# Two-layer streaming encoder on eight cores: the order of the pieces changed in layer 0, at the border of the layers, in the groups of layer 1 and at the end

## The chip, the cores and the metric

One Trainium2 chip, one program on its 8 cores. Each core works for itself on its share of the batch and never waits for another. The time is that of the slowest core, in device microseconds (us). Engines: PE (TensorE, matmuls), DVE (VectorE), ACT (ScalarE), POOL (GpSimd), and SP, which issues most transfers.

## The reference

```python
def layer0(x, caches):                       # attention and spatial gate, one input projection
    z = rmsnorm(x, g0) @ w_in                # 1024 -> 7 x 512: q k v g_a u_b v_b g_b
    o = diff_attn(q, k_all, v_all)           # 4 heads, two softmax maps each, causal in chunks of 64
    out_a = rmsnorm(o, subln) * 0.8 * silu(g_a)
    zu = gelu(u_b)
    zv = layernorm(gelu(v_b))                # per group of 128; the "values"
    out_b = zu * (tril(w_s) @ zv + b_s) * silu(g_b)
    return x + concat(out_a, out_b) @ w_out  # also k, v and zv of the sample
def layer1(x, state):                        # convolution module
    a, b, g = rmsnorm(x, g1) @ w_in          # 1024 -> 3 x 1024
    u = a * sigmoid(b)
    c = depthwise_conv31(concat(state, u)) + b_dw
    c = silu(layernorm(c)) * silu(g)
    return x + c @ w_out, last 30 rows of u  # the "states"
y = rmsnorm(layer1(layer0(x)), final_g)
# a core: 2 prompts of 2048 rows (of 16) and one running stream of 16 rows (of 8)
```

## The kernel before, in words

A core's rows are cut into 33 tiles: 32 of 128 rows and one of 16 rows (the sample, n=4). A function of plain Python, `work_order()`, writes one list of pieces `(kind, n, x)`. The program of every engine walks this same list and emits its own instructions of each piece, so the list alone sets each engine's order. Engines are in-order queues; between them stand semaphores (`at.wait_ge`). An instruction that waits holds all behind it on its engine, and nothing is reordered at run time.

**Layer 0.** While the queries of tile n are worked through (`QK`: scores on PE and exponentials on ACT, line L936; `PV`: products with the values, L793), the list `beside` is spread over the slots of that tile. It holds the projections of tile n+1 (`K` L710, `V` L693, `Q`, and `G0` to `G4` for the gates), the end of tile n-1 (`POST`, `FIN`, `FINb`: its normalised heads, `om`; `OT`: their transposes; `O`: two halves of the output product, PE L805, added to the input by DVE at L1156), and the input norm of tile n+2:

- `A0`: squares on ACT, then `rstd` on POOL (L1263, L1265).
- `A0c`: DVE scales the input, `xs = x * rstd` (L1015).
- `A0b`: PE transposes `xs` (L699), DVE multiplies it into `xnT` (L1021), which the projections read.

The values of the spatial gate go through `G2c`: sums on DVE (L1097, L1099, L1102) in turn with GpSimd's square, mean and variance (L1292 to L1300), then `G2d` (DVE L1107, GpSimd L1304 and L1306) and `ZV` (cast on DVE, L1235). `G1b` (L1090) and `G3` (L1087) are the other gate's DVE work. `V` of the next tile writes PSUM bank pB, which the second `O` add reads. ACT's copies of keys and values go through a buffer T, whose next copy (L917) waits until the transfers `ko`, `vo` out of it have landed.

**Last tile of layer 0** (n=32): `beside` is another list, with the norms of layer 1's first groups (`N1L` load, `N1` norm, `NB` transposes), the state loads (`CW`) and layer 1's input weights.

**Layer 1** works in 9 groups of up to 512 rows (group 0 is the sample and one tile, group 4 has three tiles) of 8 channel steps. A step is `PB`, `PA`, `PG` (three products, L819, banks pA, pB, pS), `u` written to `u_scr` (SP L1466) and loaded back shifted (`U`, SP L1478, 8 loads), and three steps later the convolution `CV` (32 matmuls, L831) and `ST` (row sums, L839 and L843). After its last step a group's chain over channels follows, spread over the next group's steps: `P2S`, `P2R` (reciprocal, DVE L1192), `P2A` (DVE L1199, L1202), `P2C` (ACT L997), `P2B` (DVE L1208, gives `yb`), and then the output: `XT` loads the layer's input, `TL(g,(i,j))` is half j of the output product of tile i (8 matmuls, PE L862, added by DVE L1222), `TF` its final norm (ACT L1004, POOL L1385, L1387), `TFb` the scaling and the write of y (DVE L1230). `TRU` transposes the 30 kept rows of `u` at the end of a sequence (PE L852, DVE L1213, `cst`). `WO1` loads layer 1's output weights in four parts (POOL L1367), `PASS2` the constants of the second pass (`idf` among them).

In the loop over steps, `tails` are the `TL` pieces due in this step, `late` says at which step after a group's start each piece is due, and `scaled_later` holds `TFb` pieces:

```python
        out.extend(norms[:half])
        if c != 7:
            tail(tails)
        out.append(("PG", g, c))
```

Of the kernel before, what the change touches and what calls it, by code (L numbers as in the profile page):

```python
# [138 lines left out]
def work_order():  # L139
# [88 lines left out]
    def tail(tails):  # L228
        if tails:
            out.append(tails.pop(0))  # L230
            _, g, (i, j) = out[-1]
            if j == 0 and scaled_later:
                out.append(scaled_later.pop(0))
            if j == 1:
                out.append(("TF", g, i))
                scaled_later.append(("TFb", g, i))

    for s, (g, c) in enumerate(steps):
# [1371 lines left out]
```

## Time and profile before

| what | us |
|---|---|
| three runs, median (lowest to highest) | 1844.19 (1839.82 to 1844.44) |
| the profiled execution, whole | 1842.2 |
| its slowest core (3), first to last instruction | 1840.6 |
| the other cores' spans | 1819.8 to 1840.3 |
| PE busy on core 3 | 1549.8 (84%) |
| DVE, ACT, POOL busy | 896.5 (49%), 900.1 (49%), 578.3 (31%) |
| mean granted PE clock, all cores | 0.942 to 0.946 |

The rows further down are of core 3. Times of rows are us from the start of its span. "Idle before" in brackets is how long the engine had stood still before the row's first instruction, and the arrow names what ended that wait. `xN` counts instructions that one row sums up.

### The profile page before, as it was taken

The numbers are of one execution on the slowest core, as the hardware profiler recorded it, in microseconds if no ns is written. First come the engines' busy times: TensorE is split into PE (matmuls) and PEld (weight loads), VectorE is DVE, ScalarE is ACT, GpSimd is POOL, SyncE is SP. The second block draws the span as 40 slices with busy tenths as digits, with TensorE's granted clock in tenths as the row PEclk, the third lists the DMA queues.
The fourth block names the chain that finished last, engine by engine and source line by source line (L and its number), as shares of the span: only waits on it lengthen the run. The fifth ranks groups of instructions, "written<-read, shape, count | busy, mean of one in ns | idle before, by whom it ended". The sixth has DMA issues, their size and how long they took to land.

```text
span 1840.6 us, 39640 instructions; the slowest of 8 cores (1819.8 to 1840.6 us)
## 1 busy us (share of the span) xinstructions
PE 1549.8 (84%) x13476; PEld 908.8 (49%) x13476; DVE 896.5 (49%) x1808; ACT 900.1 (49%) x1852; POOL 578.3 (31%) x805
## 2 busy tenths in 40 slices
PE   2568888788999878899899774899999899999974
PEld 1344656465676545566566553344444444444431
DVE  1265565454544665564545440135464553636465
ACT  1235355556677445466577551335354353544442
POOL 2256454444434554454434460001001010011001
PEclk9789999899999989999999976899999999999998
DMA  7926113233221212212121145545545464554423
GB/s 151 164 58 95 59 52 91 53 81 76 53 70 36 70 35 70 70 36 70 36 70 36 62 94 84 122 118 145 145 130 159 135 153 137 142 161 129 135 80 126
DMA packets 129638, 174.27 MB, mean 95 GB/s; under 512 B 35106, under 2 KB 94806, under 8 KB 129442
## 3 DMA queue, kind: packets, MB, share of 16 engines
q1 hardware_dynamic: 106834, 132.74, 25.7%
q0 software_dynamic: 22608, 39.01, 11.2%
q8 instruction: 112, 1.84, 0.4%
q14 instruction: 84, 0.69, 0.1%
HBM read 133.77 MB, written 60.01 MB: 105 GB/s over the span
## 4 chain that ended last, share of the span: by engine, by line
PE 53%; DMA 11%; DVE 10%; issue 8%; POOL 8%; ACT 6%; SPq 2%; DVEq 1%; another core or an unknown queue 0%; ACTq 0%; POOLq 0%
PE pS L831 6%; PE pA L819 5%; PE pB L819 5%; PE pS L819 5%; PE pO L793 4%; PE pB L693 4%; PE pA L693 4%; PE pM L862 3%; DMA x_scr<-xg 3%; DMA w<-w_in 3%; DMA vo<-T 3%; PE pT L862 2%; PE pS L772 2%; PE pT_ L699 2%; PE pA L710 2%
## 5 line engine op out<-in xcount | busy, mean ns | idle before, releaser
L936 ACT ACTIVATE PT<-pS 128x512 bf16<-128x512 f32 (+2 forms) x390 | 213.9, 573 | 135.5 <-PE pS L772 134.8
L693 PE MATMUL pB<-w,xnT 128*128 128x512 bf16 x640 | 156.9, 389 | 10.6 <-DMA w<-w_in 8.7
L693 PE MATMUL pA<-w,xnT 128*128 128x512 bf16 x640 | 154.3, 385 | 10.7 <-DMA w<-w_in 8.5
L936 ACT ACTIVATE PT<-pM 128x512 bf16<-128x512 f32 (+1 forms) x194 | 111.5, 575 | 90.9 <-PE pM L772 90.8
L831 PE MATMUL pS<-U,cw 128*32 128x512 bf16 (+3 forms) x2560 | 128.9, 344 | 28.8 <-DMA U<-u_scr 22.9
L793 PE MATMUL pO<-VA,PT 128*128 128x130 bf16 x2176 | 146.7, 222 | 2.3 <-ACT PT L936 2.3
L772 PE MATMUL pS<-qT,KT 128*128 128x256 bf16 x726 | 133.6, 278 | 9.3 <-ACT PT L936 9.0
L1385 POOL TENSOR_SCALAR stt<-stt 128x1 f32<-128x1 f32 (+1 forms) x33 | 7.0, 214 | 425.4 <-ACT junk L1004 425.4
L699 PE MATMUL pT_<-idb,xs 128*128 128x128 bf16 x528 | 45.6, 237 | 111.8 <-DVE xs L1015 100.6
L793 PEld LDWEIGHTS pO<-VA,PT 128*128 128x128 bf16 x2176 | 135.8, 99 | 6.2 <-issue 2.7
L968 ACT ACTIVATE SG<-pS 128x512 bf16<-128x512 f32 (+2 forms) x72 | 39.4, 547 | 154.6 <-PE pS L819 147.2
L1182 DVE SCALAR_TENSOR_TENSOR u<-tb,pB 128x512 bf16<-128x512 f32 (+2 forms) x72 | 45.3, 629 | 123.8 <-PE pB L819 99.1
L699 PEld LDWEIGHTS pT_<-idb,xs 128*128 128x128 bf16 x528 | 36.4, 105 | 133.2 <-issue 128.1
L831 PEld LDWEIGHTS pS<-U,cw 128*32 128x32 bf16 x2560 | 56.9, 98 | 88.9 <-issue 47.0
L693 PEld LDWEIGHTS pB<-w,xnT 128*128 128x128 bf16 x640 | 61.8, 100 | 74.2 <-issue 19.0
L819 PE MATMUL pA<-XN,w1a 128*128 128x512 bf16 (+2 forms) x432 | 96.5, 369 | 0.6 <-ACT tb L962 0.5
L693 PEld LDWEIGHTS pA<-w,xnT 128*128 128x128 bf16 x640 | 61.0, 99 | 72.0 <-issue 15.7
L819 PE MATMUL pS<-XN,w1a 128*128 128x512 bf16 (+2 forms) x432 | 93.2, 359 | 0.5 <-ACT SG L968 0.5
L819 PE MATMUL pB<-XN,w1a 128*128 128x512 bf16 (+2 forms) x432 | 93.0, 359 | 0.0
L862 PE MATMUL pM<-wo,yb 128*128 128x512 bf16 (+1 forms) x264 | 69.1, 409 | 27.8 <-DVE yb L1208 26.9
L772 PEld LDWEIGHTS pS<-qT,KT 128*128 128x128 bf16 x726 | 67.5, 100 | 45.3 <-issue 18.2
L1289 POOL TENSOR_TENSOR T<-T 128x512 f32<-128x512 f32 x66 | 85.7, 1299 | 9.8
(195 smaller groups left out, 3237.3 us busy)
## 6 DMA issues: line engine op xcount, KB each, us to landing
U<-u_scr SPq DMA_DIRECT2D x224, 135.0 KB, 3.2
x_scr<-xg SPq DMA_DIRECT2D x33, 512.0 KB, 2.8
x1n<-x_scr SPq DMA_DIRECT2D x33, 512.0 KB, 5.1
xg<-x SPq DMA_DIRECT2D x32, 512.0 KB, 3.9
xt<-x_scr POOLq DMA_DIRECT2D x32, 512.0 KB, 7.1
y<-xt SPq DMA_DIRECT2D x32, 512.0 KB, 3.1
ko<-T SPq DMA_DIRECT2D x32, 256.0 KB, 4.3
vo<-T SPq DMA_DIRECT2D x32, 256.0 KB, 4.3
```

Source lines behind the costliest of these rows:

```text
L693: mm = pe.matmul(bank[b][:, :], input_of(piece[1])[:, dt, :], w0[:, j, dt, :], start=dt == 0, stop=dt == 7)
L699: tr = pe.transpose(pT_[:, a * 128 : (a + 1) * 128], source[:, a * 128 : (a + 1) * 128], idb[:, :])
L710: mm = pe.matmul(bank[b][:, h * 128 : (h + 1) * 128], w0[:, j, dt, h * 128 : (h + 1) * 128], input_of(piece[1])[:, dt, :], start=dt == 0, ...
L772: mm = pe.matmul(sc[:, j - j0, :, :], keys[:, h, s * 128 : (s + 1) * 128], qT[:, n % 2, h, :, 0:w], start=j < near_j, stop=j < near_j or j ...
L793: mm = pe.matmul(bank[b][0:w, c * 130 : (c + 1) * 130], PT[:, p, k, o : o + w], values[:, key_slot(n, j), x, :], start=q == 0 and k == 0 a ...
L819: mm = pe.matmul(bank[b][:, 0:Tn], wv, XN[:, n % 2, dt, 0:Tn], start=dt == 0, stop=dt == 7)
L831: mm = pe.matmul(bank[b][32 * q : 32 * q + 32, c0 : c0 + w], cw[:, x, q, r, :], U4[:, s % 3, q, first + 4 * r : first + 4 * r + w], start= ...
L862: mm = pe.matmul(bank[b][0:w, :], yb[:, n % 2, ct, offset_of(n, i) : offset_of(n, i) + w], wo1[:, j, ct, :], start=ct == 0, stop=ct == 7)
L936: act.activation(out=PT[:, p % NPT, k, 0:e], in_=bank[b][:, 0:e], func=AF.Exp, scale=0.125).then_inc(out[b], 1)
L968: act.activation(out=SG[:, n % 2, x, 0:Tn], in_=bank["pS0"][:, 0:Tn], func=AF.Silu).then_inc(out["pS0"], 1)
L1182: dve.scalar_tensor_tensor(u[:, s % 3, 0:Tn], tb[:, x % 2, 0:Tn], 1.0, bank["pB"][:, 0:Tn], ALU.add, ALU.mult).then_inc(out["pB"], 1)
L1289: pool.tensor_tensor(T[:, tb_, :], T[:, tb_, :], T[:, ta, :], ALU.mult).then_inc(poly, 1)
```

## The change

Only the list's order changes, and with it one wait and the order of SP's first loads. No arithmetic changes.

- **A.** In every layer-0 tile `A0c` of tile n+2 stands ahead of `G2c` and `G1b` of tile n+1 instead of behind them.
- **B.** The last tile's `beside` is written anew: the first norms stand behind `G4b`, the output products `O` of tile 31 earlier, most `NB` later.
- **C.** `WO1` moves from steps 4, 6, 8, 9 of layer 1 to steps 8, 10, 11, 12, and each part also waits for that step's `PB`.
- **D.** Output products: none ahead of `PG` in a group's first step, eight of them over the keys 8 to 11 instead of 8 to 10, and `TFb` of a tile behind the next tile's second half instead of its first.
- **E.** `TRU` of a sequence's end goes from its group's last step to step 3 of the next group.
- **F.** The written-out end: the reciprocal of the last group ahead of the second output product of group 7, `TRU(8)` behind the last `P2B`, `XT(7,3)` earlier.
- **G.** SP issues the first two loads of x ahead of five small ones. In both kernels GpSimd issues the first weight loads only after these have landed.

```diff
         if n > 0:
             beside.append(("O", n - 1, 0))
-        if n + 1 < NT:
-            beside.extend([("G2c", n + 1, 0), ("G1b", n + 1, 0)])
         if n + 2 < NT:
             beside.append(("A0c", n + 2, 0))
         if n + 1 < NT:
-            beside.extend([("G3", n + 1, 0), ("G2d", n + 1, 0)])
+            beside.extend([("G2c", n + 1, 0), ("G1b", n + 1, 0), ("G3", n + 1, 0), ("G2d", n + 1, 0)])
...
         if n == NT - 1:
-            beside = [("PREP", 0, 0), ("N1L", 0, 0), ("N1L", 0, 1), ("POST", n - 1, 3), ("FIN", n - 1, 0), ("FINb", n - 1, 0)]
-            beside.extend([("CW", 0, 0), ("N1", 0, 0), ("N1L", 1, 0), ("N1", 0, 1), ("N1L", 1, 1), ("OT", n - 1, 0), ("G4", n, 0), ("G4b", n, 0)])
...
+            beside = [("PREP", 0, 0), ("N1L", 0, 0), ("N1L", 0, 1), ("POST", n - 1, 3), ("FIN", n - 1, 0), ("CW", 0, 0), ("FINb", n - 1, 0), ("OT", n - 1, 0), ("G4", n, 0), ("G4b", n, 0)]
+            beside.extend([("N1", 0, 0), ("N1L", 1, 0), ("O", n - 1, 0), ("N1", 0, 1), ("N1L", 1, 1), ("NB", 0, 0), ("W1B", 0, 0), ("CW", 0, 1), ("O", n - 1, 1), ("N1", 1, 0), ("N1L", 1, 2), ("NB", 0, 1)])
...
-    closing = {0: [("ONES", 0, 0)], 1: [("FINb", last, 0)], 3: [("OT", last, 0)], 4: [("O", last, 0), ("O", last, 1), ("WO1", 0, 0)], 6: [("PASS2", 0, 0), ("WO1", 1, 0)], 8: [("WO1", 2, 0)], 9: [("WO1", 3, 0)]}
+    closing = {0: [("ONES", 0, 0)], 1: [("FINb", last, 0)], 3: [("OT", last, 0)], 4: [("O", last, 0), ("O", last, 1)], 6: [("PASS2", 0, 0)]}
+    closing.update((s, [("WO1", k, s)]) for k, s in enumerate((8, 10, 11, 12)))
...
-        8: [("P2C", 7), ("P2B", 6), ("P2B", 7), ("XT", 1), ("TL", (0, 0)), ("TL", (0, 1)), ("XT", 2)],
-        9: [("TL", (1, 0)), ("TL", (1, 1)), ("XT", 3), ("TL", (2, 0))],
-        10: [("TL", (2, 1)), ("TL", (3, 0)), ("TL", (3, 1))],
+        8: [("P2C", 7), ("P2B", 6), ("P2B", 7), ("XT", 1), ("TL", (0, 0)), ("XT", 2)],
+        9: [("TL", (0, 1)), ("TL", (1, 0)), ("XT", 3)],
+        10: [("TL", (1, 1)), ("TL", (2, 0)), ("TL", (2, 1))],
+        11: [("TL", (3, 0)), ("TL", (3, 1))],
...
-            if j == 0 and scaled_later:
-                out.append(scaled_later.pop(0))
             if j == 1:
+                if scaled_later:
+                    out.append(scaled_later.pop(0))
                 out.append(("TF", g, i))
                 scaled_later.append(("TFb", g, i))
...
-        if c != 7:
+        if 0 < c < 7:
             tail(tails)
         out.append(("PG", g, c))
...
-        if c == 7 and ends_sequence(g) and g < NG - 1:
-            out.extend([("TRU", g, 0), ("TRU", g, 1)])
+        if c == 3 and g > 0 and ends_sequence(g - 1):
+            out.extend([("TRU", g - 1, 0), ("TRU", g - 1, 1)])
...
-    out.extend([("CV", e, 5), ("ST", e, 4), ("P2C", p, 7), ("P2B", p, 6), ("P2B", p, 7), ("CV", e, 6), ("ST", e, 5), ("XT", p, 1), ("XT", p, 2), ("CV", e, 7), ("ST", e, 6)])
+    out.extend([("P2C", p, 7), ("P2B", p, 6), ("CV", e, 5), ("ST", e, 4), ("P2B", p, 7), ("CV", e, 6), ("ST", e, 5), ("XT", p, 1), ("XT", p, 2), ("CV", e, 7), ("ST", e, 6)])
     tails = [("TL", p, (i, j)) for i in range(len(tiles_of(p))) for j in range(2)]
     tail(tails)
-    out.extend([("ST", e, 7), ("P2S", e, 0)])
-    tail(tails)
-    out.extend([("TRU", e, 0), ("XT", p, 3), ("TRU", e, 1)])
+    out.extend([("ST", e, 7), ("P2S", e, 0), ("XT", p, 3)])
     tail(tails)
     out.append(("P2R", e, 0))
+    tail(tails)
...
-    out.extend([("XT", e, 2), ("XT", e, 3)])
+    out.extend([("TRU", e, 0), ("TRU", e, 1), ("XT", e, 2), scaled_later.pop(0), ("XT", e, 3)])
...
                 at.wait_ge(*complete("O", NT - 1, 1))
+                at.wait_ge(*complete("PB", x // 8, x % 8))
```

In the changed kernel the lines behind the first edits stand two lines earlier (L1015 is L1013, L862 is L860).

DVE in one layer-0 tile (n=18), from the last head's scaling on. Before, the values' statistics (L1097 to L1102) and `ZU` stand ahead of the input scaling `xs`:

```order
L1128 RECIPROCAL stt<-pO 128x2
L1138 TENSOR_SCALAR T<-pO,stt 128x128
L1140 SCALAR_TENSOR_TENSOR T<-pO,stt,T 128x128
L1097 TENSOR_REDUCE stt<-T 128x4
L1099 TENSOR_REDUCE stt<-T 128x4
L1102 SCALAR_TENSOR_TENSOR stt<-stt 128x4
L1090 SCALAR_TENSOR_TENSOR ZU<-T 128x512
L1015 TENSOR_SCALAR xs<-xg,stt 128x1024
L1087 SCALAR_TENSOR_TENSOR SGB<-T,pA 128x512
L1107 TENSOR_SCALAR T<-T,stt 128x128 x4
L1021 TENSOR_TENSOR xnT<-pT_,cols 128x1024
L1235 CAST ZVB<-T 128x512
```

The same place of the changed kernel:

```order
L1126 RECIPROCAL stt<-pO 128x2
L1136 TENSOR_SCALAR T<-pO,stt 128x128
L1138 SCALAR_TENSOR_TENSOR T<-pO,stt,T 128x128
L1013 TENSOR_SCALAR xs<-xg,stt 128x1024
L1095 TENSOR_REDUCE stt<-T 128x4
L1097 TENSOR_REDUCE stt<-T 128x4
L1100 SCALAR_TENSOR_TENSOR stt<-stt 128x4
L1088 SCALAR_TENSOR_TENSOR ZU<-T 128x512
L1085 SCALAR_TENSOR_TENSOR SGB<-T,pA 128x512
L1105 TENSOR_SCALAR T<-T,stt 128x128 x4
L1019 TENSOR_TENSOR xnT<-pT_,cols 128x1024
L1233 CAST ZVB<-T 128x512
```

`xs` has moved ahead of four instructions; nothing else has moved.

PE at the first output product of a group of layer 1 (`pM<-wo,yb`). Before, it stands between the second and the third product of the group's first step:

```order
L819 MATMUL pA<-XN,w1a 128x512 x8
L819 MATMUL pB<-XN,w1a 128x512 x8
L862 MATMUL pM<-wo,yb 128x512 x8
L819 MATMUL pS<-XN,w1a 128x512 x8
L862 MATMUL pT<-wo,yb 128x512 x8
L831 MATMUL pS<-U,cw 32x512 x32
```

The same place of the changed kernel:

```order
L817 MATMUL pB<-XN,w1a 128x512 x8
L817 MATMUL pS<-XN,w1a 128x512 x8
L860 MATMUL pM<-wo,yb 128x512 x8
L829 MATMUL pS<-U,cw 32x512 x32
L837 MATMUL pO<-yb,onesb 128x512
L841 MATMUL pO<-ysq,onesb 128x512
L817 MATMUL pA<-XN,w1a 128x512 x8
L817 MATMUL pB<-XN,w1a 128x512 x8
L860 MATMUL pT<-wo,yb 128x512 x8
```

The third product (`pS<-XN`) now stands ahead of the first output product, and the second output product has gone to the next step.

DVE near the end, around the reciprocal of the last group (`mr<-mr`). Before, it stands behind three output adds (L1222), a `TFb` and the states' copy (`cst`):

```order
L1188 SCALAR_TENSOR_TENSOR mr<-pO,mr 128x512
L1222 TENSOR_TENSOR xt<-xt,pT 128x512
L1213 TENSOR_SCALAR cst<-pM 30x512 x2
L1222 TENSOR_TENSOR xt<-xt,pM 128x512
L1230 SCALAR_TENSOR_TENSOR xt<-xt,stt,fgb 128x1024
L1192 RECIPROCAL mr<-mr 128x512
```

The same place of the changed kernel:

```order
L1220 TENSOR_TENSOR xt<-xt,pM 128x512
L1186 SCALAR_TENSOR_TENSOR mr<-pO,mr 128x512
L1220 TENSOR_TENSOR xt<-xt,pT 128x512
L1228 SCALAR_TENSOR_TENSOR xt<-xt,stt,fgb 128x1024
L1190 RECIPROCAL mr<-mr 128x512
L1220 TENSOR_TENSOR xt<-xt,pM 128x512
```

Between the variance (`mr<-pO,mr`) and the reciprocal one add and one `TFb` are left; `cst` and one add are gone from there.

## Rows read from the trace of the kernel before

**Rows 1.** Two stretches: window, us, busy time per engine (instructions), granted PE clock, DMA share, GB/s.
```profile
602.00:1045.00 443.00, 393.41 (x3613) 263.98 (x3614) 246.75 (x590) 260.23 (x588) 208.65 (x254) 0.97 0.17 54
1160.00:1740.00 580.00, 555.32 (x4265) 252.68 (x4264) 275.04 (x389) 264.34 (x442) 56.08 (x132) 0.98 0.53 141
```

**Rows 2.** PE's waits: line, releaser, us in total, times, longest.
```profile
PE pT_ L699 <- DVE xs L1015: 100.6, 33, 15.1
PE pM L862 <- DVE yb L1208: 26.9, 8, 10.8
```

**Rows 3.** Timeline of POOL, DVE and PE in tile 18 of layer 0: start, duration.
```profile
648.67 0.55 POOL L1265 TENSOR_TENSOR stt<-stt,nhalf 128x1 f32<-128x1 f32 x1
...
652.85 0.67 DVE L1097 TENSOR_REDUCE stt<-T 128x4 f32<-128x512 f32 x1
...
655.34 0.75 DVE L1015 TENSOR_SCALAR xs<-xg,stt 128x1024 bf16<-128x1024 f32 x1
...
656.34 1.01 PE L699 MATMUL pT_<-idb,xs 128*128 128x128 bf16 x8 [3.63 <-DVE xs L1015]
...
661.46 0.68 DVE L1156 TENSOR_TENSOR xg<-xg,pB 128x512 f32<-128x512 f32 x1
...
663.73 1.89 PE L693 MATMUL pB<-w,xnT 128*128 128x512 bf16 x8
```

**Rows 4.** Timeline in tile 30: the same add and the next `V` product.
```profile
1016.64 0.68 DVE L1156 TENSOR_TENSOR xg<-xg,pB 128x512 f32<-128x512 f32 x1
...
1018.23 1.89 PE L693 MATMUL pB<-w,xnT 128*128 128x512 bf16 x8
```

**Rows 5.** ACT's waits for the values' transfer out of buffer T.
```profile
ACT T L917 <- DMA vo<-T: 25.0, 12, 5.6
```

**Rows 6.** POOL's power for the values, all tiles: ns min/median/max, first and last start.
```profile
L1300 POOL TENSOR_TENSOR stt<-stt,nhalf x33: 1041/1352/1553, 71.7 to 1042.5; 128x4 f32<-128x4 f32 x33
```

**Rows 7.** Timeline of POOL and PE at the last layer-0 tile.
```profile
1055.62 2.33 POOL L1351 TENSOR_TENSOR cw<-blk,wsh 128x256 bf16<-128x256 f32 x4
1056.02 1.01 PE L699 MATMUL pT_<-idb,om 128*128 128x128 bf16 x8 [7.80 <-POOL om L1324]
...
1060.88 0.59 PE L772 MATMUL pM<-qT,KT 128*128 128x256 bf16 x2 [3.43 <-ACT PT L936]
...
1063.24 0.59 PE L744 MATMUL pT<-ZVB,wmT 128*128 128x128 bf16 x4 [1.77 <-DVE oT L1151]
```

**Rows 8.** Timeline of SP, POOL and PE at the start of layer 1.
```profile
1116.40 5.06 SPq L1478 DMA_DIRECT2D U<-u_scr  x8
1117.04 2.97 POOL L1367 DMA_DIRECT2D wo<-w_out  x4 [12.53 <-PE pA L805]
...
1133.85 1.27 PE L831 MATMUL pS<-U,cw 128*32 128x16 bf16 x64 [14.35 <-DMA U<-u_scr]
...
1156.81 1.01 PE L852 MATMUL pM<-idf,uo 128*16 128x128 f32 x4 [7.07 <-DMA idf<-c_idf]
```

**Rows 9.** DMA issues of `U`, whole span: count, KB each, median us to landing.
```profile
U<-u_scr SPq DMA_DIRECT2D x224, 135.0 KB, 3.2
```

**Rows 10.** PE timeline: first output product of a middle group; states of group 4.
```profile
1375.35 3.47 PE L862 MATMUL pM<-wo,yb 128*128 128x512 bf16 x8 [2.33 <-DVE yb L1208]
...
1446.37 0.60 PE L852 MATMUL pM<-idf,uo 128*30 128x128 f32 x4 [3.49 <-DVE cst L1213]
```

**Rows 11.** Timeline at the end: ACT's standard deviation, DVE's reciprocal, PE's first product after it.
```profile
1778.05 0.70 ACT L989 ACTIVATE mr<-mr,stt 128x512 f32<-128x512 f32 x1
...
1784.33 1.28 DVE L1230 SCALAR_TENSOR_TENSOR xt<-xt,stt,fgb 128x1024 f32<-128x1024 f32 x1
1785.53 3.34 DVE L1192 RECIPROCAL mr<-mr 128x512 f32<-128x512 f32 x1
...
1811.83 3.57 PE L862 MATMUL pM<-wo,yb 128*128 128x512 bf16 x8 [10.76 <-DVE yb L1208]
```

**Rows 12.** SP's timeline at the start: its issue of the loads of x.
```profile
3.35 0.90 SPq L1397 DMA_DIRECT2D xg<-x  x2
```

More of the change, by code:

```diff
@@ L191, in work_order @@
         if n == NT - 1:
-            beside = [("PREP", 0, 0), ("N1L", 0, 0), ("N1L", 0, 1), ("POST", n - 1, 3), ("FIN", n - 1, 0), ("FINb", n - 1, 0)]
-            beside.extend([("CW", 0, 0), ("N1", 0, 0), ("N1L", 1, 0), ("N1", 0, 1), ("N1L", 1, 1), ("OT", n - 1, 0), ("G4", n, 0), ("G4b", n, 0)])
-            beside.extend([("NB", 0, 0), ("W1B", 0, 0), ("CW", 0, 1), ("N1", 1, 0), ("N1L", 1, 2), ("NB", 0, 1), ("O", n - 1, 0), ("CW", 0, 2), ("N1", 1, 1)])
-            beside.extend([("N1L", 1, 3), ("NB", 1, 0), ("O", n - 1, 1), ("CW", 0, 3), ("N1", 1, 2), ("NB", 1, 1), ("CW", 0, 4), ("N1", 1, 3), ("NB", 1, 2)])
+            beside = [("PREP", 0, 0), ("N1L", 0, 0), ("N1L", 0, 1), ("POST", n - 1, 3), ("FIN", n - 1, 0), ("CW", 0, 0), ("FINb", n - 1, 0), ("OT", n - 1, 0), ("G4", n, 0), ("G4b", n, 0)]
+            beside.extend([("N1", 0, 0), ("N1L", 1, 0), ("O", n - 1, 0), ("N1", 0, 1), ("N1L", 1, 1), ("NB", 0, 0), ("W1B", 0, 0), ("CW", 0, 1), ("O", n - 1, 1), ("N1", 1, 0), ("N1L", 1, 2), ("NB", 0, 1)])
+            beside.extend([("CW", 0, 2), ("N1", 1, 1), ("N1L", 1, 3), ("NB", 1, 0), ("CW", 0, 3), ("N1", 1, 2), ("NB", 1, 1), ("CW", 0, 4), ("N1", 1, 3), ("NB", 1, 2)])
             beside.extend([("CW", 0, 5), ("CW", 0, 6), ("CW", 0, 7), ("NB", 1, 3)])
@@ L1390, in sync_program @@
         at = Seen(sp)
+        for n in range(2):
+            sp.dma_start(out=xg[:, n, :], in_=x_d.ap()[0, rows_of(n), :]).then_inc(x_in[n], 16)
         sp.dma_start(out=rbt[:, :], in_=rb_d.ap()).then_inc(rb_in, 16)
@@ L1395, in sync_program @@
         sp.dma_start(out=cols[:, :, :], in_=cols_d.ap()).then_inc(cols_in, 16)
-        for n in range(2):
-            sp.dma_start(out=xg[:, n, :], in_=x_d.ap()[0, rows_of(n), :]).then_inc(x_in[n], 16)
         sp.dma_start(out=wst[:, :, :], in_=ws_d.ap().rearrange("g i j -> i g j")).then_inc(ws_in, 16)
```

## The prediction

> **What bounds the kernel now.** I read the table of busy time by stretches first. In layer 1's steady part PE is busy 555 of 580 us, at a granted clock of 0.98 [rows 1]: little is to be had there but waits. In the second half of layer 0 it is busy 393 of 443 us, so 50 us in some fifteen tiles are waits. The list of PE's waits names them: the transposes of the scaled input (L699) wait 100.6 us for DVE's `xs`, once in each tile, 15.1 of it at the start [rows 2]. The second entry is the output product waiting for `yb`, 26.9 us in 8 places, 10.8 of it at the end. The change goes at both, and at waits around the border of the layers.
>
> The sum is made against the profiled execution (1842.2 us); the median of the runs is 2 us above it, which is less than the 0.3% (5.5 us) that a measurement of this kernel can tell from no change.
>
> **A, `xs` ahead of the statistics (30 tiles).** Nothing is added or removed; DVE's 0.75 us for `xs` changes places. In tile 18 the input's rstd is ready at 648.67 + 0.55 = 649.22, the statistics begin at 652.85, and `xs` at 655.34 [rows 3]. With `xs` first it begins at 652.85, 2.5 us earlier, against PE's wait of 3.63. So the wait does not vanish (1.1 is left), and more important, what is late next is another chain: statistics, GpSimd's power, centring, gain and offset, the cast, and then the second output add, which must read bank pB before the next `V` product writes it. That add ends at 661.46 + 0.68 = 662.14 and `V` starts at 663.73: a slack of 1.59 us, not 3.63. In tile 30 it is 1018.23 - 1017.32 = 0.91 [rows 4]. I took this slack in all 30 tiles (0.15 to 2.93 us); the smaller of wait and slack sums to 32 us, 1.07 a tile. Against it stands that the statistics themselves now begin behind `xs`. Of the 0.75 us DVE waited 0.23 anyway for GpSimd's square, so the chain comes 0.5 us later, 15 us over 30 tiles where nothing else covers it. In 12 tiles ACT waits for the transfer of the values out of T (25.0 us) [rows 5]; there the tile's period is set by that transfer, neither gain nor delay counts. Both ends: where the delay counts fully and 12 tiles give nothing, 18 x (1.07 - 0.5) = 10 us; where it is hidden by what DVE now waits less, 32 us; a little more than that if the slow output product returns to its full clock. I take 25 (range 10 to 38), nearer the upper end, since DVE is busy only 247 of 443 us in this stretch [rows 1] and `xs` may often fit into its idle time ahead of the statistics.
>
> Will the neighbours slow each other? GpSimd's power of the statistics (L1300) takes 1.04 us at least and 1.35 at the median, 1.55 at most [rows 6]; DVE's own instructions next to it keep their length. With `xs` earlier, it lies beside GpSimd's square instead of beside the power. I cost this at nothing; if it costs, 0.3 us a tile.
>
> The Trainium skill ("SBUF — State Buffer", sections "SBUF: two separate sides" and "Who interferes with whom") says that certain VectorE operations and GpSimd share one pair of ports under an exclusive lock, and that whichever starts first makes the other wait for its whole length. By this rule the moved scaling could hold GpSimd's square, or be held by it. The trace so far shows lengthening of a third, not blocking; the rule belongs to the first rival below.
>
> **B, the last tile.** Before, ACT's exponentials stand behind two norm squares that wait for the reload of x; PE then waits 3.43 us for `PT`, and 1.77 for the copy `oT`, which stands behind the norms' scaling on DVE [rows 7]. Both norms move behind these: -5.2. Against it, `CW(0,0)`, 2.33 us on GpSimd, now stands ahead of `om`, for which PE already waits 7.80; `om` follows DVE's gain by then, so about half of it shows: +1.1. Net -4, range -9 (half of the 7.80 goes too) to +2 (the later norms are waited for by layer 1's first product).
>
> **C, output weights later.** Four loads of 512 KB are issued at 1117.04, in the middle of the `U` loads of 1116.40 to 1121.46, and the convolution waits 14.35 us for these, until 1133.85 [rows 8]. A `U` load usually lands 3.2 us after its issue [rows 9]: 1124.7, so 9 us of the 14.35 go. The states' transpose waits 7.07 us for `idf`, loaded behind the same traffic. Together up to 16 us with the rest of the 7.07. But in this group SP issues one step's eight loads in 5.06 us and must first write the same step's `u`; with the landing that is a chain of over 8 us a step, which holds the next steps. I take 11 (6 to 15). The loads now fall in group 1, two steps apart or one, beside its own `U` loads; they are needed only at step 16. I count that at nothing, as a step there is over twice as long as one of group 0 (512 rows for 144) and covers more; if it is not covered, it can cost up to the 9 us again, which is the fifth rival.
>
> **D and E, output products behind the third product; states later.** At 7 groups PE waits for `yb` at the first output product, 26.9 - 10.8 = 16.1 us in all [rows 2]. Eight matmuls of 512 columns take 1.89 us at full rate [rows 3], and this much now lies ahead of it: 7 x 1.73 = 12 us (the smallest of the waits is 1.73). After some waits the product itself is slow, 3.47 us in place of 1.89 [rows 10]; three such, half of it returned: 2.5. The states of group 4 wait 3.49 us for `cst` in between [rows 10]; three steps on, DVE has less queued: about 1. Sum 15, range 8 to 18. The price: `TFb` of a tile comes half a tile later and y's write with it; the buffer is free for the next `XT` that much later. PE's products cover this; uncovered it would cost the length of `TFb`, 1.28 us [rows 11], in each group, some 9 us.
>
> **F, the end.** The variance's root is ready at 1778.75; the reciprocal starts at 1785.53, behind two adds, a `TFb` and `cst` [rows 11]. With one add and one `TFb` ahead it starts near 1779.6: -5.9. The add (0.7) and `TFb` (1.3) that went behind it lie now in the chain over channels, where DVE sets the pace: +2. `cst` leaves this stretch, for which I take an add's 0.7; at its new place PE's transposes fill the wait of 10.76 us before the last group's product. Sum -5, range -9 to +1.
>
> **G, the start.** The loads of x are issued at 3.35, after five small ones that fill most of the time before [rows 12]; first in the queue they go some 2 us earlier, and GpSimd's weight loads, which wait for them, too. PE's first products wait for x and for weights, so -2 (0 to -3).
>
> Sum: 25 + 4 + 11 + 15 + 5 + 2 = 62, thus **1842.2 - 62 = 1780 us**.
>
> **The rivals.**
>
> *Layer 0 gives nothing.* The DVE-GpSimd chain is the real bound: the slack of 1.07 us a tile is eaten by 0.75 us of `xs` ahead of it and the 0.3 us by which GpSimd's neighbour is lengthened. Then A is 0 and the time 1842.2 - 37 = 1805. For it: the small slacks of tiles 18 and 30, and the rows of the power. Against it: DVE's idle time, near half of the stretch. The port rule of the Trainium skill's page "SBUF — State Buffer", with full blocking in each tile, comes out at this same place. Chance 0.20.
>
> *Layer 0 gives more.* The values' chain has more give than I read, and `xs` brings its whole 2.5 us in the 19 tiles that do not wait for a transfer: 48 us. Then 1842.2 - 48 - 37 = 1757. For it: PE's full wait of 3.63. Against it: bank pB. Chance 0.12.
>
> *Slower: `xs` waits for its rstd at the head of DVE's queue.* Everything behind it (statistics, `ZU`, the centring) then waits too, and for those GpSimd, the cast, the add and `V`. The margin in tile 18 is 652.85 - 649.22 = 3.63 us. It decides from the point at which rstd comes later than that; each us beyond it costs 31 us, and with the 37 of the other parts lost only at 1.2 us beyond, 4.8 us later than now. At 2 us beyond: 1842.2 - 37 + 62 = 1867. Against it: nothing ahead of the rstd moves. Chance 0.05.
>
> *No change:* the waits reappear one for one at the next consumer, in both layers: 1842. In layer 1 PE is busy 96% already, and the waits under D are real idle time, so 0.04.
>
> *The output weights' traffic moves its damage along:* C is 0, 1842.2 - 51 = 1791. It lies inside the range. Chance 0.05, and 0.54 is left for the forecast itself.
>
> **How the numbers follow.** 1780 is the likeliest case's sum. With its terms' bounds the range would be 1755 to 1811; the ends move seldom together, and the likeliest case has 1765 to 1797. The two layer-0 rivals lie at 1757 and 1805, each with a spread of 6 us. The range 1753 to 1810 takes these in and leaves out the slower case, no change, and tails. Faster by over 0.3%: 0.91; within: 0.04; slower: 0.05.
>
> **What would show it.** The list of PE's waits: L699 on `xs` falls from 100.6 to about 45 to 60 us, and not to 15; new waits of `V` or K for the add of bank pB, or longer ones of DVE for GpSimd, take its place. The wait of the output product for `yb` falls from 26.9 to about 12. The convolution's 14.35 us become 5 or less. The last group's reciprocal starts some 30 us after the last `u` product's end as before, less 6. PE's busy time stays within 10 us of 1550. The prediction is wrong if L699's wait falls and layer 0 (until the last tile's transposes at 1056) is no shorter, or if `xs` itself shows a wait for the rstd.

## The result, and the profile after

The changed kernel takes 1828.3 us (median; 1824.4 to 1831.4) against 1842.0 for the kernel before: ratio 0.9926 (95% interval 0.9898 to 0.9955), 13.7 us less. The forecast was 62 us less, with a range from 1753 to 1810; the time lies outside it. So the direction was right and the size wrong by a factor of over four. One die of the chip was disturbed in a number of runs; the ratios leave these out, and the stretches of `tru_back` below are read from the other die (cores 0 to 3).

To see where the time went I cut the timeline of every core at the same events: DVE's `xs` of tiles 2 and 32, DVE's `u` of a step of layer 1 (numbered 0 to 71), and DVE's last instruction. Medians over the eight cores, in us:

```
stretch                               before   after   change   forecast
start to xs of tile 2                   99.8    99.0     -0.8   G  -2
layer 0, xs of tile 2 to tile 32       907.5   906.8     -0.7   A  -25
last tile, to the first u               89.6    94.5     +4.9   B  -4
groups 0 and 1 (u 0 to u 16)           119.4   117.5     -1.9   C  -11
groups 2 to 7 (u 16 to u 64)           465.5   461.2     -4.3   D, E  -15 (all groups)
first seven steps of the last group     72.7    69.3     -3.4
from the last u to the end              76.7    69.9     -6.8   F  -5
```

These stretches scatter from run to run: eight of the kernels below have the same list up to tile 31, and their layer 0 takes 900.6 to 908.5 us. With the same list the last tile takes 93.7 to 95.0, and groups 0 and 1 take 117.1 to 119.0. So -0.7 for A is no change, and differences of 2 us in the smaller stretches say little.

PE's waits of the changed kernel (line, releaser: us, times, longest; the slowest core, 2), against [rows 2]:

```profile
PE pT_ L697 <- DVE xs L1013: 32.9, 17, 8.5
PE pB L708 <- DVE xnT L1019: 24.1, 11, 3.0
PE pA L708 <- DVE xnT L1019: 21.6, 13, 2.7
...
PE pM L850 <- DVE cst L1211: 19.6, 3, 9.2
...
PE pS L829 <- DMA U<-u_scr: 12.9, 6, 3.5
...
PE pB L691 <- DVE xg L1154: 5.1, 10, 0.8
...
PE pM L860 <- DVE yb L1206: 4.4, 6, 1.0
```

The wait for `xs` fell from 100.6 to 32.9 us; but 45.7 us of waits of the K products for `xnT` stand there, which were 2.2. The wait for `yb` fell from 26.9 to 4.4 (D and F). The wait for `cst` rose from 5.8 to 19.6, and 9.2 of that is F's: `TRU(8)` now stands where the last group's product waited 10.8 us for `yb`, so there a wait mostly changed its name.

A short tile of layer 0, core 3, to be held against [rows 3]; POOL, DVE and PE in order of time:

```profile
634.33 1.03 POOL L1290 TENSOR_TENSOR T<-T 128x512 f32<-128x512 f32 x1
634.57 1.34 DVE L1013 TENSOR_SCALAR xs<-xg,stt 128x1024 bf16<-128x1024 f32 x1
...
636.16 0.61 PE L697 MATMUL pT_<-idb,xs 128*128 128x128 bf16 x8 [2.06 <-DVE xs L1013]
...
639.51 1.11 DVE L1105 TENSOR_SCALAR T<-T,stt 128x128 f32<-128x128 f32 x4 [0.76 <-POOL stt L1298]
640.54 1.21 DVE L1019 TENSOR_TENSOR xnT<-pT_,cols 128x1024 bf16<-128x1024 bf16 x1
...
642.04 2.93 PE L708 MATMUL pB<-xnT,w 128*128 128x128 bf16 x32 [3.00 <-DVE xnT L1019]
642.17 1.27 POOL L1304 TENSOR_TENSOR T<-T,gvbb 128x512 f32<-128x512 f32 x1
643.55 0.43 DVE L1233 CAST ZVB<-T 128x512 bf16<-128x512 f32 x1 [1.79 <-POOL T L1304]
643.89 0.68 DVE L1154 TENSOR_TENSOR xg<-xg,pA 128x512 f32<-128x512 f32 x1
```

The transposes are done at 636.8, and still `xnT` starts at 640.54: ahead of it on DVE stands the centring (L1105), which waits for GpSimd's power. `xs` itself takes 1.34 us in place of 0.75. And the add that frees the bank for V stands behind the cast (L1233), which waits 1.79 us for GpSimd.

### The profile page after: what moved, and what is told of

Its sections match the earlier page's. It is cut to its first block, busy times and chain, and to the rows that moved or that the text cites. A ratio compares the mean times of both kernels' runs of the same rounds, so it can differ in the third digit from the quotient of the medians.

```text
span 1827.8 us, 39644 instructions; the slowest of 8 cores (1810.5 to 1827.8 us)
## 1 busy us (share of the span) xinstructions
PE 1545.5 (85%) x13476; PEld 907.5 (50%) x13476; DVE 914.6 (50%) x1808; ACT 900.6 (49%) x1852; POOL 578.7 (32%) x805
## 4 chain that ended last, share of the span: by engine, by line
PE 44%; DVE 14%; DMA 12%; issue 9%; POOL 9%; ACT 6%; SPq 3%; DVEq 1%; ACTq 0%; POOLq 0%
PE pS L829 5%; PE pA L817 5%; PE pB L817 5%; PE pS L817 4%; DMA vo<-T 4%; PE pA L691 4%; PE pB L691 4%; DMA x_scr<-xg 4%; PE pM L860 3%; PE pO L791 3%; PE pT L860 3%; SPq L1477 2%; POOL T L1304 2%; POOL T L1302 2%; PE pS L770 2%
## 5 line engine op out<-in xcount | busy, mean ns | idle before, releaser
L691 PE MATMUL pA<-w,xnT 128*128 128x512 bf16 x640 | 158.5, 392 | 18.0 <-DMA w<-w_in 12.4
L791 PEld LDWEIGHTS pO<-VA,PT 128*128 128x128 bf16 x2176 | 134.7, 98 | 12.6 <-issue 9.5
L817 PE MATMUL pA<-XN,w1a 128*128 128x512 bf16 (+2 forms) x432 | 100.9, 380 | 7.5 <-ACT tb L960 4.4
L708 PE MATMUL pA<-xnT,w 128*128 128x128 bf16 x1056 | 73.3, 234 | 25.9 <-DVE xnT L1019 21.6
L1376 POOL DMA_DIRECT2D xt<-x_scr x33 | 20.4, 621 | 229.9 <-DMA y<-xt 229.5
L1285 POOL TENSOR_SCALAR T<-T 128x512 f32<-128x512 f32 x66 | 41.9, 635 | 156.4 <-ACT T L916 156.1
L974 ACT ACTIVATE yb<-pS,cols 128x512 bf16<-128x512 f32 (+2 forms) x72 | 45.7, 635 | 84.8 <-PE pS L829 84.7
L708 PE MATMUL pB<-xnT,w 128*128 128x128 bf16 x992 | 65.7, 229 | 24.1 <-DVE xnT L1019 24.1
```

Of the source, the lines that this page charges most:

```text
L691: mm = pe.matmul(bank[b][:, :], input_of(piece[1])[:, dt, :], w0[:, j, dt, :], start=dt == 0, stop=dt == 7)
L708: mm = pe.matmul(bank[b][:, h * 128 : (h + 1) * 128], w0[:, j, dt, h * 128 : (h + 1) * 128], input_of(piece[1])[:, dt, :], start=dt == 0, ...
L791: mm = pe.matmul(bank[b][0:w, c * 130 : (c + 1) * 130], PT[:, p, k, o : o + w], values[:, key_slot(n, j), x, :], start=q == 0 and k == 0 a ...
L817: mm = pe.matmul(bank[b][:, 0:Tn], wv, XN[:, n % 2, dt, 0:Tn], start=dt == 0, stop=dt == 7)
L974: act.activation(out=yb[:, n % 2, x, 0:Tn], in_=bank["pS1"][:, 0:Tn], func=AF.Identity, bias=cols[:, 2, x : x + 1])
L1285: pool.tensor_scalar(T[:, tb_, :], T[:, tb_, :], 0.044715, 1.0, ALU.mult, ALU.add).then_inc(cube, 1)
```

## Experiments on layer 0: A, and what stands behind it

**a_only**: the kernel before with A alone.

```diff
-            beside.extend([("G2c", n + 1, 0), ("G1b", n + 1, 0)])
-            beside.append(("A0c", n + 2, 0))
+            beside.append(("A0c", n + 2, 0))
+            beside.extend([("G2c", n + 1, 0), ("G1b", n + 1, 0)])
```

> The kernel before with part A alone (the input scaling xs ahead of the values' statistics in each layer-0 tile). Compared are the medians over the eight cores of the stretch from xs of tile 2 to xs of tile 32. Theory 1 (the wait moved): xs comes earlier, but DVE's xnT still stands behind the values' centring, which waits for GpSimd; PE's wait of about 100 us at the transposes falls to some 35 and some 40 to 50 us of waits of the K and V products for xnT appear, so the stretch is at most 4 us shorter, the whole 1838 to 1842 against 1842. Theory 2 (A gives the forecast 25 us by itself, and something later in the changed kernel took it back): stretch 25 us shorter, whole near 1817.

Measured: 904.7 us for layer 0 in place of 907.5; the whole took 1837.9 and 1835.2 us (two runs) beside 1838.2 for the kernel before. Theory 1: A is worth under 4 us by itself; nothing later took 25 us back. The next stretch, the last tile, is 2.3 us longer with A alone (91.9 for 89.6), so about half of B's apparent loss belongs to A. Why A lengthens it is not shown.

**a0b_early**: the changed kernel, `xnT` ahead of the centring.

```diff
-("G3", n + 1, 0), ("G2d", n + 1, 0)]), ("A0b", n + 2, 0), ("ZV", n + 1, 0)
+("G3", n + 1, 0)]), ("A0b", n + 2, 0), ("G2d", n + 1, 0), ("ZV", n + 1, 0)
```

> The changed kernel, with the transposes piece A0b (PE's transposes and DVE's xnT) moved ahead of G2d (the values' centring on DVE, gain and offset on GpSimd). Theory 1 (queue order: xnT was held by the centring in front of it): the waits of the K and V products for xnT, 46 us in the changed kernel, fall under 10, layer 0 is 15 to 25 us shorter, the whole 1803 to 1813 against 1828. Theory 2 (the bound is the DVE-GpSimd chain of the values and the add that frees bank pB, or ports shared by the two engines): the waits for xnT turn into waits of V for the add, 9 us now, 35 or more then, and the whole stays within 4 us of 1828.

Measured: ratio to before 1.0099 (1.0061 to 1.0136), 1859.7 us; layer 0 takes 930.8. My theory fell. Its rival named the wait that came, V's for the add, but not the size: it had the whole within 4 us of 1828. The waits for `xnT` are gone from the head of the list, and others stand there (core 0):

```profile
PE pA L691 <- DVE xg L1154: 41.4, 15, 4.3
PE pB L691 <- DVE xg L1154: 38.7, 15, 3.6
```

One tile of core 3 shows the chain:

```profile
667.22 1.10 DVE L1105 TENSOR_SCALAR T<-T,stt 128x128 f32<-128x128 f32 x4
...
669.88 1.26 POOL L1304 TENSOR_TENSOR T<-T,gvbb 128x512 f32<-128x512 f32 x1
671.24 0.43 DVE L1233 CAST ZVB<-T 128x512 bf16<-128x512 f32 x1 [2.92 <-POOL T L1304]
671.58 0.68 DVE L1154 TENSOR_TENSOR xg<-xg,pB 128x512 f32<-128x512 f32 x1
672.41 1.89 PE L691 MATMUL pB<-w,xnT 128*128 128x512 bf16 x8 [2.91 <-DVE xg L1154]
```

DVE stands idle 2.92 us ahead of the cast, with the add ready behind it since the output product's end at 665.9, and V waits 2.91 us for that add. It needs nothing from the cast; only the list puts it there.

**o_zv**: the changed kernel, second output product ahead of the cast. **o_early**: the same ahead of the centring, with `xnT` ahead of it too.

```diff
-            beside.append(("ZV", n + 1, 0))
-            beside.append(("O", n - 1, 1))
+            beside.append(("O", n - 1, 1))
+            beside.append(("ZV", n + 1, 0))          # o_zv
+            A0b(n+2), O(n-1,1), G2d(n+1), ZV(n+1)    # o_early: the order of the pieces
```

> The changed kernel with only the second output product and its add moved ahead of the cast ZV (the centring stays ahead of xnT). Theory 1 (queue): V's wait for the add (9 us) goes and nothing else, since xnT is still held by the centring: stretch 907 less 3 to 9, the whole 1819 to 1826. Theory 2: no change, within 3 us of 1828.

> The changed kernel with the order of layer 0's pieces A0c, G2c, G1b, G3, A0b, O(n-1,1), G2d, ZV: xnT ahead of the values' centring, and the second output add (which frees the bank that V writes) ahead of centring and of the cast. Theory 1 (both waits come from what stands in front on DVE's queue): the waits for xnT and for the add of the earlier runs are gone together, some 50 us of PE's waits with them, the stretch from xs of tile 2 to xs of tile 32 is 15 to 30 us shorter than the changed kernel's 907, the whole 1798 to 1813. Theory 2 (the DVE-GpSimd chain of the values bounds the tile itself): the wait reappears at the spatial product for the cast or at ACT's copies, the stretch is 900 or more.

Measured: o_zv 0.9767 (0.9704 to 0.9829), layer 0 in 862.7 us. That is far more than either theory gave; the waits for `xnT` stand nearly unchanged (42.4 on core 0), so what the add held was more than V's 9 us: it releases V, and SP's write of the tile to `x_scr`, which waits for it. o_early 0.9591 (0.9577 to 0.9605), 1765.1 us, layer 0 in 840.3; the 66 us are over twice its expectation of 15 to 30. PE's waits there (core 6):

```profile
PE pT_ L697 <- DVE xs L1013: 28.2, 16, 8.5
PE pO L791 <- DVE T L1138: 26.6, 18, 3.7
...
PE pB L708 <- DVE xnT L1019: 4.9, 9, 1.1
PE pA L708 <- DVE xnT L1019: 4.2, 6, 1.4
```

In the layer-0 stretch ACT waits 28.5 us for `vo` in the changed kernel, 9.3 in o_zv and 7.1 in o_early (means over the cores; 21.3 before). That SP's queue is the link is argued from the order of its issues; no run isolates it.

**noa_oe**: o_early without A. **before_ozv**: the kernel before with o_zv's edit alone. They close the square.

```diff
-            A0c(n+2), G2c(n+1), G1b(n+1), G3(n+1)    # o_early
+            G2c(n+1), G1b(n+1), A0c(n+2), G3(n+1)    # noa_oe
```

> The changed kernel in the order of o_early, but with part A undone (statistics and ZU ahead of the input scaling, as before); xnT and the second output add stay ahead of centring and cast. It asks what A is worth once nothing holds xnT and the add. Theory 1 (A's gain was real and only blocked behind it): layer 0 from tile 2 to tile 32 some 15 to 30 us longer than o_early's 840, the whole 1780 to 1795. Theory 2 (the add of the output product was the only bound, A is worth nothing anywhere): 840 within 5, the whole 1762 to 1770.

> The kernel before with one thing changed: in layer 0 the second output product and its add stand ahead of the cast ZV. With A this took 44 us from layer 0 (907 to 863). Theory 1 (A's gain was blocked by the add behind the cast, so without A the add has little to give): 890 to 905 in place of 907.5, the whole 1825 to 1840. Theory 2 (the add was the bound whatever A does): 863 to 875, the whole 1798 to 1810, and A is worth nothing with the centring ahead of xnT.

Measured: noa_oe 0.9878 (0.9842 to 0.9914), before_ozv 0.9875 (0.9859 to 0.9891). Layer 0, in us:

```
                                         without A     with A     A's worth
as before                                  907.5        906.8         1
add ahead of the cast                      887.5        862.7        25
add and xnT ahead of the centring          897.8        840.3        58
xnT alone ahead of the centring              -          930.8
```

So A is worth nothing, 25 or 58 us, by what stands behind it. In before_ozv the add gives 20 us without A (887.5 lies below its theory 1 and above theory 2): the two edits together give 45, each alone 20 and 1. In noa_oe A is worth twice what I had expected.

Waits are not all of it. Core 3 in the layer-0 stretch of before, the changed kernel, o_zv and o_early: window, us, busy time of PE, PEld, DVE, ACT and POOL (instructions), granted PE clock, DMA share, GB/s:

```profile
98.93:1009.94 911.01, 795.50 (x7368) 535.31 (x7368) 491.38 (x1175) 519.06 (x1173) 431.06 (x530) 0.96 0.24 61
99.11:1006.17 907.06, 785.84 (x7338) 529.65 (x7339) 507.10 (x1175) 517.28 (x1170) 428.77 (x530) 0.97 0.24 62
91.95:951.65 859.70, 771.76 (x7340) 526.16 (x7339) 506.89 (x1175) 517.37 (x1170) 429.50 (x530) 0.98 0.25 65
94.83:934.63 839.80, 766.75 (x7340) 523.68 (x7339) 502.10 (x1174) 518.86 (x1170) 429.53 (x530) 0.99 0.25 67
```

For almost the same instructions PE is busy 795.5 us at a mean granted clock of 0.96 and 766.8 us at 0.99. Over all cores (medians), of o_zv's 44 us against the changed kernel 32 are shorter waits and 13 shorter busy time of PE; of o_early's 67 us against before, 43 and 26. From before to the changed kernel PE's waits in this stretch went from 118.9 to 122.4 us: what fell at `xs` came back in full elsewhere.

## Experiments on the last tile: B

**no_b**: B undone. **cw_alone**: `CW(0,0)` back behind `FINb`. **b_mend**: this, and `W1B` right behind `FINb`.

```diff
-("FIN", n - 1, 0), ("CW", 0, 0), ("FINb", n - 1, 0), ("OT", n - 1, 0)
+("FIN", n - 1, 0), ("FINb", n - 1, 0), ("CW", 0, 0), ("OT", n - 1, 0)                  # cw_alone
+("FIN", n - 1, 0), ("FINb", n - 1, 0), ("W1B", 0, 0), ("CW", 0, 0), ("OT", n - 1, 0)   # b_mend
```

> The changed kernel with part B undone: the last layer-0 tile's list as before. Theory 1 (B costs: convolution weights on GpSimd ahead of om lengthen DVE's gain beside them, and the later first norms hold the loads of x and of layer 1's weights back): from xs of tile 32 to the first product u of layer 1 some 89 us as before in place of 95, the whole 1822 to 1825. Theory 2 (the stretch ends with transfers at a fixed time, whatever the list): the stretch stays at 95, the whole at 1828.

> The changed kernel with only CW(0,0) moved behind FINb; W1B stays. b_mend moved both and took the last tile's stretch from 94.5 to 89.0. Theory 1 (the longer gain on DVE beside GpSimd is the smaller part): 93 to 93.5, and the gain L1144 ahead of om takes about 1.1 us again in place of 2.5. Theory 2 (it is the whole): 89 to 90.

> The changed kernel with two pieces of the last tile's new list moved: the first convolution weights CW(0,0) behind FINb, and layer 1's second weight load W1B right behind FINb too (it stood behind the second norm). Theory 1 (B costs because CW lengthens DVE's gain beside it and because W1B is issued later, so that the reload of x meets it at the end): from xs of tile 32 to the first u of layer 1 at most 91 us in place of 94.5, the whole 1822 to 1825. Theory 2 (it is the later norms alone that the first product waits for): the stretch stays at 94 to 95.

The last tile's stretch: changed kernel 94.5, no_b 91.7, cw_alone 92.8, b_mend 89.0 (ratios to before of the three: 0.9953, 0.9915, 0.9910). B costs 2.8 us; the whole of no_b (0.9923 to 0.9984) doesn't tell so small a difference. cw_alone gives 1.7 of it back, more than expected, and `W1B` 3.8 more: both parts of b_mend's theory 1 hold. Against no_b, B so mended gives 2.7 us. The trace shows the first at once. Changed kernel, core 3, POOL, DVE and PE:

```profile
1051.93 2.47 POOL L1349 TENSOR_TENSOR cw<-blk,wsh 128x256 bf16<-128x256 f32 x4
1052.06 2.49 DVE L1144 SCALAR_TENSOR_TENSOR T<-T,stt,subgb 128x128 f32<-128x128 f32 x4 [2.15 <-POOL stt L1316]
1054.69 1.15 POOL L1322 TENSOR_TENSOR om<-T,SGA 128x512 bf16<-128x512 f32 x1 [0.29 <-DVE T L1144]
...
1056.21 0.58 PE L697 MATMUL pT_<-idb,om 128*128 128x128 bf16 x4 [9.15 <-POOL om L1322]
```

cw_alone, core 3:

```profile
1055.84 1.14 DVE L1144 SCALAR_TENSOR_TENSOR T<-T,stt,subgb 128x128 f32<-128x128 f32 x4 [2.15 <-POOL stt L1316]
1057.12 1.15 POOL L1322 TENSOR_TENSOR om<-T,SGA 128x512 bf16<-128x512 f32 x1 [1.40 <-DVE T L1144]
1058.23 2.33 POOL L1349 TENSOR_TENSOR cw<-blk,wsh 128x256 bf16<-128x256 f32 x4
1058.63 1.01 PE L697 MATMUL pT_<-idb,om 128*128 128x128 bf16 x8 [7.80 <-POOL om L1322]
```

DVE's gain of four instructions takes 2.49 us beside `CW` and 1.14 alone; the wait for `om` is 9.15 or 7.80, as in [rows 7].

## Experiments on layer 1: C and E

**tru_back**: E undone. **tru_ahead**: `TRU` in its new step, but ahead of that step's `N1`. **c_undone**: C undone (also the wait for `PB`), E kept. **nob_tru**: B and E undone.

```diff
-        if c == 3 and g > 0 and ends_sequence(g - 1):
-            out.extend([("TRU", g - 1, 0), ("TRU", g - 1, 1)])      # behind N1, CV, ST
+        if c == 7 and ends_sequence(g) and g < NG - 1:
+            out.extend([("TRU", g, 0), ("TRU", g, 1)])              # tru_back
+        if c == 3 and g > 0 and ends_sequence(g - 1): ...           # tru_ahead: the same lines behind PG
+    closing = {..., 4: [..., ("WO1", 0, 0)], 6: [("PASS2", 0, 0), ("WO1", 1, 0)], 8: [("WO1", 2, 0)], 9: [("WO1", 3, 0)]}   # c_undone
```

> The changed kernel with part E undone: the states' transposes of a sequence's end stand again at the end of the group's last step. Theory 1 (head of the queue on DVE: at the new place the copy cst stands behind an input scaling of the next norm, which waits for GpSimd, and PE's second transpose waits for the copy): PE's wait for cst falls from 19.6 to under 6 us in three places, the first stretch of layer 1 keeps the time that the later weight loads gave, the whole 1812 to 1818. Theory 2 (that time went to the weight loads themselves, which now meet group 1's U loads): the whole within 4 us of 1828.

> The changed kernel with the states' transposes TRU in the same step of the next group, but ahead of that step's input norm N1 in the list instead of behind it, so that DVE's copy cst no longer stands behind the scaling that waits for GpSimd. Theory 1 (head of DVE's queue): PE's wait for cst falls from 19 to under 8 us, the first two groups take 109 to 112 us in place of 117.5, groups 3 and 4 155 to 157 in place of 159; the whole 1814 to 1819. Theory 2 (the later step is what costs, wherever in it the pieces stand): 1825 to 1829.

> The changed kernel with part C undone: layer 1's output weights loaded at steps 4, 6, 8, 9 and without the wait for the step's product. Theory 1 (C is worth about 10 us in group 0, and E's cost in group 1 hid it): the first two groups take 125 to 129 us in place of 117.5, the whole 1836 to 1840. Theory 2 (group 1's waits absorb it, so C gives nothing beside E at its new place): 117 to 119, the whole 1828.

> The changed kernel with parts B and E undone. The single runs gave 2.8 us for B (stretch from xs of tile 32 to the first u) and 8 + 3.6 us for E (the first two groups, and groups 3 and 4). Theory 1 (separate places, the gains add up): 14 us below the changed kernel, 1812 to 1817. Theory 2 (one hides the other, since the first layer-1 groups are paced by transfers that start at the same time anyway): 1817 to 1821.

```
                          before  after  tru_back  tru_ahead  c_undone  nob_tru  best2
groups 0 and 1             119.4  117.5     109.4      113.3     120.2    110.5  114.2
groups 4 and 5 (u 32-48)   156.3  159.0     155.4      151.3     159.1    154.9  155.6
ratio to before              1   0.9926    0.9904     0.9867    0.9947   0.9881 0.9528
```

C without E gives 119.4 - 109.4 = 10 us (nob_tru: 9; what D does in group 1 is in it), and beside E 120.2 - 117.5 = 2.7, little more than the scatter. E costs 0.8 us without C and 8 with it, and 3.6 later on. c_undone thus fell between its theories: C takes 9.7 us off PE's waits for `U` without E (19.9 to 10.2, means over the cores) and 5.1 beside it (17.7 to 12.6); why, is not shown. At E's new place this stands (changed kernel, core 3; ACT, DVE, PE):

```profile
1172.29 0.60 PE L850 MATMUL pM<-idf,uo 128*16 128x128 f32 x4
1176.38 1.06 ACT L951 ACTIVATE xs<-x1n 128x1024 bf16<-128x1024 f32 x1 [6.69 <-DMA x1n<-x_scr]
...
1178.76 0.75 DVE L1158 TENSOR_SCALAR xs<-x1n,stt 128x1024 bf16<-128x1024 f32 x1 [8.01 <-POOL stt L1359]
...
1179.64 0.67 DVE L1211 TENSOR_SCALAR cst<-pM 16x512 f32<-16x512 f32 x1
1180.46 1.01 PE L850 MATMUL pM<-idf,uo 128*16 128x128 f32 x4 [7.57 <-DVE cst L1211]
```

The first half of the states is transposed at 1172.9, its copy `cst` stands on DVE behind the scaling of the next norm, and that waits for a reload of x; both halves use bank pM, so PE waits 7.57 us. But at the old place the same transposes wait as long, for their constants (tru_back, core 3):

```profile
1144.62 1.01 PE L850 MATMUL pM<-idf,uo 128*16 128x128 f32 x4 [6.84 <-DMA idf<-c_idf]
```

So in groups 0 and 1 this wait is not E's 8 us: in all `TRU` waits 7.9 us there in tru_back and 5.6 in the changed kernel (means over the cores). What grew are the convolution's waits, for `U` from 10.2 to 12.6 and for ACT's `ysq` from 0.5 to 4.9, and PE's busy time, from 89.4 to 93.0; what drives them stays open. tru_back took 1822.2 us, between its two theories, and its wait for `cst` is 13.8 on core 3 and not under 6. In groups 4 and 5, tru_ahead turns the wait of 4.57 us for `cst` into 1.00, and these groups ("3 and 4" in some expectations) take 151.3 us, the best of all: 7.7 less than the changed kernel, 4.6 of it busy time of PE (146.2 to 141.6, granted clock 0.96 to 0.99). In group 1 it still waits 7.47 us, since the scaling of the step before has not run yet; so its sum of waits for `cst` stayed at 18.7, against its expectation, though the time came out close to theory 1 (1819.4). Of this sum 9.2 us lie in the last group. nob_tru's stretches are 2.4, 7.0 and 4.1 us shorter than the changed kernel's, near the 14 of its theory 1, but its whole, 1819.0 us, lies in the range of theory 2.

**best1**: o_early, b_mend, tru_back together. **best2**: the same with `TRU` in step 1 of the next group.

> The order of o_early, the last tile of b_mend, and part E undone, together. If the places are separate, the stretches add up: 840 for layer 0, 89 for the last tile, 709 for layer 1, so 1765 - 5.5 - 11 = 1748; if the first groups of layer 1 are paced by transfers from a fixed point, 1753 to 1758.

> best1 with the states' transposes in step 1 of the next group, behind its third product and ahead of any input norm of that group. Theory 1 (DVE's queue is clear there and the constants have landed): the first two groups 106 to 110 us in place of best1's 111, groups 3 and 4 151 to 153 in place of 155, the whole 1743 to 1748. Theory 2 (these waits are paced by the reload of x that the norms wait for): within 3 us of best1's 1751.

Measured: best1 0.951 (0.9481 to 0.9539), beats both kernels: 1749.8 to 1760.2 us, median 1753.0, at the lower edge of the second range that I had given; layer 0 in 842.2, last tile 89.6, groups 0 and 1 111.3. best2 0.9528 (0.9514 to 0.9541): its groups 0 and 1 take 114.2 and not 106 to 110, so a place without a scaling ahead does not suffice. `TRU` waits only 0.9 us for `cst` there, and the convolution 11.8 for `U` and 7.2 for `ysq` (means over the cores). What else paces these two groups stays open.

## The prediction, step by step

The prediction named a sign of being wrong, a fallen wait at L699 with a layer 0 that is no shorter, and this came. Its range was also added up wrong: the bounds of its own terms give 1750 to 1821 us and not 1755 to 1811; the 1828.3 measured lie outside both.

**A, 25 us: wrong, 0.7 measured, and this is most of the miss.** The trace did show the wait for `xs` at 100.6, and it fell to 32.9, below the 45 to 60 that I named. The failed step is "what is late next": I took one next-late chain, the add into bank pB, and called its distance to `V` a slack of 1.07 us a tile that the change could use. Two things were missed. First, `xnT` stands on DVE behind the centring, and in short tiles the K product took it at once; one tile ahead of [rows 3] the trace of before even has a wait (PE):

```profile
632.98 1.95 PE L710 MATMUL pB<-xnT,w 128*128 128x128 bf16 x32 [0.41 <-DVE xnT L1021]
```

Second, the chain to the add begins behind `xs` now. Its centring in tile 18 of before:

```profile
657.09 1.11 DVE L1107 TENSOR_SCALAR T<-T,stt 128x128 f32<-128x128 f32 x4 [0.40 <-POOL stt L1300]
```

From its head to the centring it was 657.09 - 652.85 = 4.24 us in tile 18 and is 639.51 - 634.57 = 4.94 above, so all that stands behind the centring comes 0.7 us later, where I had taken 0.5 and only in part. The delay then reaches K (3.00 us of wait above) and V. Of the two the add decides: in o_zv the waits for `xnT` are still there, and A is worth 25 us; with both freed it is 58. Third, in size: "I cost this at nothing". `xs` takes 1.35 us at the median and not 0.75, beside GpSimd's square:

```profile
L1013 DVE TENSOR_SCALAR xs<-xg,stt x33: 745/1350/1404, 17.3 to 1013.2; 128x1024 bf16<-128x1024 f32 x33
```

GpSimd's power, free of its neighbour, took less, 1.04 us in place of the 1.35 of [rows 6]:

```profile
L1298 POOL TENSOR_TENSOR stt<-stt,nhalf x33: 1033/1039/1378, 83.3 to 1048.4; 128x4 f32<-128x4 f32 x33
```

My first rival, *layer 0 gives nothing*, had the right outcome for layer 0 and partly the right reason (`xs` ahead of the chain); I gave it 0.20. The rule of the Trainium skill that I had set beside it ("SBUF — State Buffer", "Who interferes with whom"), that one of the two engines waits for the other's instruction to end, agrees with the row in kind: the square ends at 635.36, and `xs`, begun at 634.57, ends 0.55 us behind it, in place of 0.75 us after its own start. Had it waited and then taken its full 0.75 us, it would have ended 0.20 us later than it did. That A can pay is shown by the square: 25 us with the add freed.

**B, -4: wrong in sign**, +4.9 on the stretch, of which 2.8 are B's (no_b) and 2.3 A's. I had the price of `CW` ahead of `om` at 1.1; it is 1.35 at the wait and 1.7 in the stretch. What I did not see is that `W1B` stands behind the second norm in the list and moves later with it, which costs 3.8 (b_mend against cw_alone); that layer 1's weights then meet the last reloads of x is argued.

**C, 11: right in size without E** (10 in tru_back against before), and mostly gone beside E. The wait for `idf`, of which the sum took a part, did not move: 7.07 us before, 6.84 in tru_back. **E, a gain of about 1: wrong**, a loss of 8 and 3.6. "DVE has less queued" was said of the new place; I did not name what is queued ahead of `cst` there, and in groups 4 and 5 the wait is 4.57 us for 3.49.

**D, 14.5 of the 15: short, about 11 measured.** The stretches of the five groups that have no states give 9.8 us, and groups 4 and 5 another 1.4 with the states at their old place (nob_tru), which is within the scatter: a_only, whose layer 1 is as before, takes 153.9 us there beside 156.3. Only with the states at tru_ahead's place do these two give 5.0, which makes 14.8 for D and a mended E together. In the changed kernel 5.0 turned into -2.7 by E.

**F, 5: 6.8 measured.** The changed kernel's reciprocal begins half a microsecond after the root is ready, in place of 6.8 (slowest core; ACT and DVE):

```profile
1773.14 0.71 ACT L987 ACTIVATE mr<-mr,stt 128x512 f32<-128x512 f32 x1
1773.19 1.28 DVE L1228 SCALAR_TENSOR_TENSOR xt<-xt,stt,fgb 128x1024 f32<-128x1024 f32 x1
...
1774.39 3.34 DVE L1190 RECIPROCAL mr<-mr 128x512 f32<-128x512 f32 x1
```

The 2 us that I charged for the add and `TFb` behind it did not show. **G, 2: 0.8**, within the spread of the start (93.7 to 109.5 us over cores); `xs` of tile 0 came 2.8 us earlier, and then the first tiles wait for weights.

## What to carry to other kernels

When an operation is moved ahead in an in-order queue, follow not only its consumer but every instruction that stays behind it, and every one that stands between that consumer's result and the next need; a wait of 100 us is worth what the second-latest chain allows. Ask of each instruction that waits for another engine what ready work stands behind it: here one add behind a cast held 20 us alone and 45 with the change, and a test of single parts would have thrown the change away. The gains of two edits are not simply added: C gives 10 us without E and 2.7 beside it. A shorter wait can be worth more than its length: in layer 0 PE's products got shorter too, at a granted clock of 0.99 in place of 0.96.

## What the runs showed of the hardware

Two element-wise operations of DVE between SBUF tensors lengthened beside one of GpSimd: `xs` from 0.75 to 1.34 us beside a square of 1.03, four gains from 1.14 to 2.49 beside four products of 2.47. GpSimd's own square and `CW` kept their length within 6% (1.03 and 2.47 beside, 1.04 and 2.33 apart), while its power took 1.35 beside `xs` and 1.04 apart. In each of the three rows the one that began later grew. Not every pair does it: beside the square, before, DVE's sum (L1097) kept its 0.67 us.
